# Ranking the experts from all five tiles' counts instead of four, with one expert still chosen early

**Profile.** The page is one execution under the profiler, slowest core; times in us unless marked ns, Lnnn a source line. Parts: engine busy times, 40 slices in busy tenths (PEclk is TensorE's granted clock), DMA queues, the critical chain, the costliest instruction groups (busy, mean ns, idle before and its releaser), DMA issues.

```text
span 1809.0 us, 52101 instructions
## 1 busy us (share of the span) xinstructions
PE 1651.6 (91%) x21069; PEld 976.2 (54%) x21070; DVE 737.6 (41%) x2212; ACT 342.4 (19%) x679; POOL 207.1 (11%) x276
## 2 busy tenths in 40 slices
PE   4999999898899959997999999998999998999977
PEld 1555456467775535553555555554555554555533
DVE  1431427437552773332333433442334333333317
ACT  0002212443110111221222222221122221222200
POOL 0000010110001211110111111110111110111126
PEclk9999999899898969997999999999999999999979
DMA  9624131840756279999889889989999899999994
GB/s 347 248 92 173 47 111 42 270 133 15 201 163 160 105 281 415 375 417 417 318 330 418 335 331 416 418 333 416 399 419 414 333 417 415 417 417 417 418 342 177
DMA packets 170557, 538.67 MB, mean 298 GB/s; under 512 B 24810, under 2 KB 75182, under 8 KB 137732
## 3 DMA queue, kind: packets, MB, share of 16 engines
q1 hardware_dynamic: 144080, 501.34, 71.5%
q0 software_dynamic: 7392, 22.81, 3.5%
q10 hardware_dynamic: 19028, 13.77, 2.4%
HBM read 502.57 MB, written 35.17 MB: 297 GB/s over the span
## 4 chain that ended last, share of the span: by engine, by line
PE 38%; DMA 18%; SPq 5%; DVE 1%; issue 1%; ACT 0%; ACTq 0%; POOLq 0%; POOL 0%; DVEq 0%
PE psum L1960 24%; DMA arena<-in_w_down 17%; PE psum L1968 12%; SPq L1871 3%; SPq L1876 1%; PE psum L1791 1%; PE psum L1775 1%; PE psum L1782 0%; DMA arena<-d_u,arena 0%; DVE arena L1828 0%; DVE arena L1820 0%; DVE arena L1822 0%; DVE arena L1817 0%; ACTq L1950 0%; DVE arena L1833 0%
## 5 line engine op out<-in xcount | busy, mean ns | idle before, releaser
L1960 PE MATMUL psum<-arena 128*32 128x192 f32 (+1 forms) x11904 | 673.9, 384 | 44.2 <-DMA arena<-in_w_up 29.2
L1960 PEld LDWEIGHTS psum<-arena 128*32 128x32 f32 x11904 | 393.7, 111 | 323.6 <-issue 41.0
L1968 PE MATMUL psum<-arena 128*32 128x256 f32 x5952 | 344.9, 382 | 13.1 <-DMA arena<-in_w_down 12.8
L2024 DVE STREAM_TRANSPOSE arena<-psum 128x320 f32<-128x320 f32 (+1 forms) x186 | 83.7, 450 | 557.4 <-PE psum L1960 557.4
L1968 PEld LDWEIGHTS psum<-arena 128*32 128x32 f32 x5952 | 182.0, 110 | 147.8 <-DVE arena L2037 31.9
L1943 ACT ACT_TABLE_LOAD x93 | 119.3, 1283 | 240.7 <-issue 224.1
L1943 ACT ACTIVATE arena<-arena 128x160 f32<-128x160 f32 (+1 forms) x186 | 57.6, 310 | 400.1 <-DVE arena L2029 400.1
L428 PE MATMUL psum<-arena 128*128 128x512 f32 (+1 forms) x320 | 115.1, 521 | 0.7 <-DMA arena<-in_w_in 0.7
L1919 POOL COPY arena<-arena 128x1 uint32 (+1 forms) x94 | 17.1, 181 | 853.4 <-DVE arena L2018 848.6
L1922 POOL DMA_INDIRECT arena<-d_u,arena x94 | 92.1, 980 | 74.0 <-POOL arena L1919 74.0
L428 PEld LDWEIGHTS psum<-arena 128*128 128x128 f32 x320 | 56.9, 190 | 59.0 <-issue 57.3
(11 more groups left out here) (381 smaller groups left out, 1397.9 us busy)
## 6 DMA issues: line engine op xcount, KB each, us to landing
arena<-in_w_up SPq DMA_DIRECT2D x128, 2048.0 KB, 21.8
arena<-in_w_down SPq DMA_DIRECT2D x64, 2048.0 KB, 31.1
arena<-in_w_ada SPq DMA_DIRECT2D x10, 2048.0 KB, 19.4
d_y<-arena ACTq DMA_DIRECT2D x372, 32.0 KB, 5.8
arena<-in_w_in SPq DMA_DIRECT2D x5, 2048.0 KB, 7.7
d_y<-arena SPq DMA_DIRECT2D x1, 10240.0 KB, 33.0
arena<-in_cache_ckv SPq DMA_DIRECT2D x8, 1024.0 KB, 6.0
arena<-d_q SPq DMA_DIRECT2D x32, 144.0 KB, 3.4
```

The costliest lines, as they stand in the source:

```text
L1960: ins = pe.matmul(S[h][c * U:(c + 1) * U, 0:2 * U * (b1 - b0)].rearrange("p (g b j) -> p g b j", g=2, j=U), xT[:, 2 * q + k, :], up[par][q ...
L1968: ins = pe.matmul(Y[c * U:(c + 1) * U, 0:256], hidT[:, n, :], down[par][n // 4][:, n % 4, c * 256:(c + 1) * 256], start=(n == 0), stop=(n ...
L2024: dve.transpose(wide, S[h][:, 0:2 * U * w]).then_inc(s["h_turned"], 1)
```

**Timings so far.**

| what | value |
|---|---|
| time, median of 3 (range) | 1810.81 us (1805.99 to 1815.82) |
| profiled execution, time / span | 1810.8 / 1809.0 us |
| TensorE busy | 1651.6 us (91%) |
| VectorE / ScalarE / GpSimd busy | 737.6 / 342.4 / 207.1 us |
| mean granted TensorE clock | 0.958 |
| DMA | 538.67 MB, mean 298 GB/s |
| TensorE idle in front of the up matmuls (L1960) | 44.2 us, 29.2 of it for the up weights |
| TensorE idle in front of the down matmuls (L1968) | 13.1 us, 12.8 of it for the down weights |
| chain that ended last | TensorE 38%, DMA 18%, SyncE's queue 5% of the span |

**Computes.**

```python
D_MODEL, N_EXPERTS, TOP_K, D_FF = 1024, 32, 4, 1024

def moe(t, p):                                    # t: (640, 1024)
    logits = jnp.einsum('nd,de->ne', t, p['router_w']) + p['router_b']
    vals, idx = lax.top_k(logits, TOP_K)
    wts = jax.nn.softmax(vals, axis=-1).reshape(-1)
    ...
    def expert_block(args):
        e, toks, w = args
        hh = t[toks] @ p['w_up'][e] + p['b_up'][e]            # w_up[e]: 1024 x 2048, 8 MB
        glu = jnp.minimum(hh[:, :D_FF], SWIGLU_LIMIT)
        lin = jnp.clip(hh[:, D_FF:], -SWIGLU_LIMIT, SWIGLU_LIMIT)
        y = (glu * jax.nn.sigmoid(SWIGLU_ALPHA * glu) * (lin + 1.0)) @ p['w_down'][e] + p['b_down'][e]   # 4 MB
        return y.astype(jnp.float32) * w[:, None]
    ...
    out = jax.ops.segment_sum(...)                # each token adds its 4 rows
```

**Patch.** The early part now only finds the largest expert other than expert 0 by four tiles' counts and writes it as the first of the order. A row `boost` puts expert 0 and that expert at ranks 0 and 1; once the counts of all five tiles are there, `boost` is added to them, and all ranks and the rest of the order are worked out from the sum. The two tables of ranks have new contents.

```diff
--- before.py
+++ after.py
@@ -45,8 +45,8 @@
 MAX_UNITS = TOK * TOPK // U + NE + NS - NL
 HOT = MAX_UNITS
 RING_AT = [[43960, 48056, 15288, 11192, 19384, 23480], [31672, 27576, 3000, 7096, 35768, 39864]]
-LONG_RANK = [4, 2, 1, 3, 5, 6, 12, 7, 10, 11, 26]
-SHORT_RANK = [0, 21, 30, 17, 28, 29, 16, 31, 23, 19, 27, 22, 14, 25, 15, 24, 8, 13, 20, 9, 18]
+LONG_RANK = [1, 3, 4, 2, 6, 5, 18, 17, 14, 19, 24]
+SHORT_RANK = [0, 30, 25, 20, 29, 22, 15, 23, 31, 13, 28, 27, 16, 26, 11, 21, 9, 8, 10, 7, 12]
 RING_USED = [64, 80, 48, 48, 48] + [0] * 7
 PARTS = ((0, 5), (5, 8))
 BIAS_AT = 1200
@@ -1345,19 +1345,19 @@
     NR = 1 + 2 * (KMAX - 1)
     o = 23404 + NT * TOPK * HOT
     small = []
-    for n in [NE] * 8 + [NR * NE] * 3 + [KMAX * NL] * 2 + [2 * NS] * 3 + [NE, P, HOT, 2, 2, 2, NR + 1, NR + 1, 2]:
+    for n in [NE] * 9 + [NR * NE] * 3 + [KMAX * NL] * 2 + [2 * NS] * 3 + [NE, P, HOT, 2, 2, 2, NR + 1, NR + 1, 2]:
         small.append(o)
         o += n
     assert o <= 27576
-    key, keyT, above, at_expert, at_rank, per, own_need, own_id = (v.cut(small[i], NE) for i in range(8))
-    pack, placed, placed_row = (v.cut(small[i], NR, NE) for i in range(8, 11))
-    part_of, part_of_i = v.cut(small[11], KMAX, NL), v.cut(small[12], KMAX, NL).bitcast(U32)
-    seg, seg_end, seg_at = (v.cut(small[i], NS, 2) for i in range(13, 16))
-    rep1, rep, half = v.cut(small[16], NE), v.cut(small[17], P), v.cut(small[18], HOT)
-    quarter = v.cut(small[19], 2)
-    quarter_i, rk = v.cut(small[20], 1).bitcast(U32), v.cut(small[20] + 1, 1)
-    need_sum, id_sum = v.cut(small[21], 1), v.cut(small[21] + 1, 1)
-    placed_sum, thr = v.cut(small[22], NR), v.cut(small[23], NR)
+    key, keyT, above, at_expert, at_rank, per, own_need, own_id, boost = (v.cut(small[i], NE) for i in range(9))
+    pack, placed, placed_row = (v.cut(small[i], NR, NE) for i in range(9, 12))
+    part_of, part_of_i = v.cut(small[12], KMAX, NL), v.cut(small[13], KMAX, NL).bitcast(U32)
+    seg, seg_end, seg_at = (v.cut(small[i], NS, 2) for i in range(14, 17))
+    rep1, rep, half = v.cut(small[17], NE), v.cut(small[18], P), v.cut(small[19], HOT)
+    quarter = v.cut(small[20], 2)
+    quarter_i, rk = v.cut(small[21], 1).bitcast(U32), v.cut(small[21] + 1, 1)
+    need_sum, id_sum = v.cut(small[22], 1), v.cut(small[22] + 1, 1)
+    placed_sum, thr = v.cut(small[23], NR), v.cut(small[24], NR)
     need_row, id_row = v.cut(21208, NE), v.cut(21240, NE)
     over = v.cut(21900, KMAX - 1, NT, NE)
     nbi = v.cut(22400, NE).bitcast(U32)
@@ -1634,15 +1634,13 @@
             dve.wait_ge(s["pos_acc"], 1)
             early = S[0][:, (NT - 1) * NE:NT * NE]
             link(dve.scalar_tensor_tensor(key, early, float(U), iota[:, 0:NE], ALU.mult, ALU.subtract))
-            link(dve.memset(key[:, 0:1], 1e6))
-            link(dve.transpose(keyT, key))
-            link(dve.tensor_tensor(above, key, keyT, ALU.is_gt))
-            link(dve.tensor_reduce(rk, above, AX.X, ALU.add))
-            link(dve.tensor_scalar(at_expert, v.const[:, C_RANK:C_RANK + NE], rk[:, 0:1], None, ALU.is_equal))
-            link(dve.transpose(at_rank, at_expert))
-            link(dve.tensor_tensor_reduce(own_id, at_rank, iota[:, 0:NE], 1.0, 0.0, ALU.mult, ALU.add, id_sum))
-            link(dve.transpose(id_row, id_sum.to_broadcast([P, NE])))
-            dve.tensor_copy(v.order[0:1, :], id_row[0:1, :]).then_inc(s["order_ready"], 1)
+            link(dve.tensor_reduce(rk, key[:, 1:], AX.X, ALU.max))
+            link(dve.tensor_scalar(above, key, rk[:, 0:1], None, ALU.is_equal))
+            link(dve.memset(above[:, 0:1], 0.0))
+            link(dve.tensor_tensor_reduce(own_id, above, iota[:, 0:NE], 1.0, 0.0, ALU.mult, ALU.add, id_sum))
+            dve.tensor_copy(v.order[0:1, 0:1], id_sum[0:1, :]).then_inc(s["order_ready"], 1)
+            link(dve.scalar_tensor_tensor(boost, above, 5e5, iota[:, 0:NE], ALU.mult, ALU.subtract))
+            dve.memset(boost[:, 0:1], 1e6)
             dve.memset(pack[:, :, :], 0.0)
             dve.tensor_reduce(rep1, v.ident.rearrange("p (c r) -> p r c", c=4), AX.X, ALU.add)
             link(dve.tensor_copy(quarter_i, v.const[:, C_TOK:C_TOK + 1]))
@@ -1656,10 +1654,20 @@
             weights(NT - 1)
 
             dve.wait_ge(s["pos_acc"], 2)
-            link(dve.tensor_scalar(nbi, S[0][:, NT * NE:(NT + 1) * NE], float(U - 1), None, ALU.add))
-            link(dve.tensor_scalar(nbi, nbi, 5, None, ALU.logical_shift_right))
+            c = S[0][:, NT * NE:(NT + 1) * NE]
+            dve.tensor_scalar(nbi, c, float(U - 1), None, ALU.add)
+            link(dve.scalar_tensor_tensor(key, c, float(U), boost, ALU.mult, ALU.add))
+            dve.tensor_scalar(nbi, nbi, 5, None, ALU.logical_shift_right)
+            link(dve.transpose(keyT, key))
+            link(dve.tensor_tensor(above, key, keyT, ALU.is_gt))
+            link(dve.tensor_reduce(rk, above, AX.X, ALU.add))
+            link(dve.tensor_scalar(at_expert, v.const[:, C_RANK:C_RANK + NE], rk[:, 0:1], None, ALU.is_equal))
+            link(dve.transpose(at_rank, at_expert))
+            dve.tensor_tensor_reduce(own_id, at_rank, iota[:, 0:NE], 1.0, 0.0, ALU.mult, ALU.add, id_sum)
             link(dve.tensor_tensor_reduce(own_need, at_rank, nbi, 1.0, 0.0, ALU.mult, ALU.add, need_sum))
+            dve.transpose(id_row, id_sum.to_broadcast([P, NE]))
             link(dve.transpose(need_row, need_sum.to_broadcast([P, NE])))
+            dve.tensor_copy(v.order[0:1, 1:], id_row[0:1, 1:])
             link(dve.tensor_tensor(per, need_row, v.const[:, C_LEAST:C_LEAST + NE], ALU.max))
 
             mul, off = (v.const[:, C_PART + m * KMAX * NL:C_PART + (m + 1) * KMAX * NL
```

**Estimate beforehand.** The prediction took TensorE and DMA to bound the expert stage in turn, its end set by 30 loads plus DMA idle. From 1810.8 us it took 30 us of idle and added 1.2 us for ranking: 1782 us, range 1765 to 1802.

**Outcome.** The kernel now needs 0.62% less time.

| what | before | after |
|---|---|---|
| median (range), 7 runs each | 1810.57 us (1805.99 to 1815.82) | 1800.76 us (1796.59 to 1825.45) |
| ratio to before, 95% interval | | 0.9938 [0.9922, 0.9953] |
| profiled execution, span | 1809.0 us | 1796.1 us |
| first matmul of the experts | 692.07 us | 691.94 us |
| last down weights landed | 1734.27 us | 1723.96 us |

What follows compares the result with a forecast made beforehand.

Steps and rivals of the forecast that it cites:

- what bounds the stage: Expert stage, about 692 to 1737 us: the sum that counts is 30 loads plus DMA idle.
- who sits where: Expert order: first four groups of three shorts hold 13, 11, 11, 15 units; group openers have 1, 2, 3, 2, 3.
- the idle time before, and so the difference: DMA gaps over the expert stage: about 95 us before, about 60 to 65 after, so about 30 us less.
- the forecast's own sum: Whole kernel: 1810.8 - 30 us of DMA idle + 1.2 us of ranking = 1782 us.
- where the idle time sits: DMA idle after the change: 33 us in the first group, 9 second, 20 fourth, almost none behind.
- the longer ranking: Ahead of the experts, ranking moves behind the fifth tile's counts: 1.8 us, less 0.5 given back, so 1.2 us added.
- The shorter early choice: Early part, ahead of the ranking: being shorter, it gives about 0.5 us back.
- The slower side that was named: First group's extra idle (33 against about 10 us) not won back, middle ranks' counts being wrong: 1835 us; slower 0.05.

**Why the gain was a third of the forecast.**

**What made the kernel faster.** With counts of all five tiles the experts stand where the tables mean them to. The DMA, which carries 30 loads of 12 MB after the first expert matmul, loses 51 us to gaps instead of 62 (by the bytes that it moved, against the 416 GB/s of a full stretch), and the last load lands 10.2 us earlier, counted from that matmul (1032.0 against 1042.2 us). By the busy share of the DMA's engines the gaps are 49 and 56 us, which would leave 3 us of the 10 unexplained; by the bytes the gaps account for all of it.

That the exact counts are enough for the gain, and the new tables without them are not, two runs show. The new code with the old tables (the first long place then has the rows of one expert and the weights of another, with as many units as the old tables give it) took 1801.75 us, 0.9949 of before. By the units counted in its trace, only two short places differ from before: one has 2 units instead of 1, and a later one 1 instead of 2, with which the 9 us of idle time between 1300 and 1450 us are gone. The old code, which counts four tiles, with the new tables took 1809.79 us, 1.0009 of before: its last load landed as early after the first expert matmul as in the changed kernel (1032.1 us), but a unit of 10.4 us stood behind it. What the new tables add to exact counts is not clear of the noise (1800.76 against 1801.75 us).

**Right: what bounds the stage.** The forecast said that the sum that counts is the loads plus the DMA's idle time. In five orders of the experts the landing of the last load, counted from the first expert matmul, less the idle time by the bytes is 980 or 981 us, while idle time went from 49 to 72 us. That alone follows from every order carrying the same bytes at the same rate. What shows that the DMA's gaps, and not TensorE's 93 units alone, set the end is one swap: putting a 3-unit expert into the first group in place of a 1-unit one raised idle time by 21 us and the time by 18 us (1818.83 us), with TensorE no less busy while the DMA stood still and with the same units in all.

**Right at the start, off further on: who sits where.** It was forecast, from unit counts read off the chain, that the first four groups would hold 13, 11, 11 and 15 units, and that the short experts that open the first five groups would have 1, 2, 3, 2 and 3. The trace of the changed kernel (128 up matmuls a unit, counted from one expert's first step to the next one's) has 13, 12, 11 and 14 units, and 1, 2, 2, 2 and 2 in the openers. The loads at the start fit the forecast: they were issued at 749.99, 792.26 and 823.40 us, as 5, 4 and 3 units from one load to the next give. The sorted counts that were taken as six experts of 3 units, six of 2 and thirteen of 1 are five, eight and twelve; the sum of 93 is right. This cost little: idle time in the two groups that were off came out at 8 and 18 us for the 9 and 20 forecast.

**Wrong: the idle time before, and so the difference.** This is the step that failed. The forecast set "about 95 us" of idle time before against "60 to 65" after, and took 30 us off. Measured, it was 62 and 51 us by the bytes (56 and 49 by the share). The forecast itself prices a load among others at 32.1 us (1623.18 to 1655.27 us of the kernel before). With that price for each load, laid one behind the other from their issue times, the kernel before has 71 us of gaps and the changed one 60, which is 11 us less. With 31 us a load it is 97 and 89 us. So the 95 fits a price of 31 us and the 60 to 65 one of 32.1; how either was worked out is not on record. One microsecond a load is 26 to 29 us of idle time that never was, and with one price on both sides, 31, 32.1 or 32.5 us (63 and 54), the difference is 8 to 11 us. With 11 us of idle time and the 0.4 us that the ranking added, the forecast's own sum comes to 1800 us; 1800.76 was measured. The mechanism and its sign were right, its size was about three times too large (30 against 10.5 us).

**Right in place, too large at the start: where the idle time sits.** For after, 33 us were forecast in the first group, 9 in the second, 20 in the fourth and almost none elsewhere. Measured by the share, it is 23 us in the first (up to 828 us), 8 in the second (up to 955), 18 in the fourth (1083 to 1242) and none elsewhere. In the first group the DMA stayed full until about 737 us (a share of 0.70 from 730 to 740 us), 39 us behind the issue at 697.30 us, and not 32.1: about 7 us of what the forecast called idle, by this estimate, went to something else; what it was, was not followed. The first group still pays 19 us more than before for its ten-unit expert. What makes up for it is that no idle time is left behind 1230 us, where before had 9, and 17 us less between 800 and 1230.

**Wrong, and small: the longer ranking.** 1.2 us were forecast to be added ahead of the experts, as the ranking now waits for the fifth tile. From the first step of the early choice to the gather that opens the stage it took 25.75 us in both profiles of the old code and 26.15 to 26.17 in the three of the new one: 0.4 us added. The ranking itself cost what was forecast (its closing step starts 2.95 us behind the fifth tile's counts instead of 1.19, so 1.76 us for the 1.8). The shorter early choice gave back 0.76 us instead of 0.5 (6.78 instead of 7.54 us to those counts), and the two steps behind the ranking, which were not changed, run 0.57 us faster (the last section has the rows).

**The slower side that was named**, the first group's extra idle time not won back because the counts for the middle ranks are wrong, did not come, although some of those counts were wrong. A loss that was not named came in the run of the new tables with four tiles' counts (1809.79 us): one expert of two units stood at the very end, and the 10.4 us of a unit behind the last load took the whole gain.

**What to carry to other kernels.**

Take both sides of a difference in one way: two readings of a trace, or two walks by one rule, and check the rule on the kernel before, whose end is known. Idle time of a queue is read from the bytes that it moved or from its busy share, not from gaps between issues; where many transfers follow each other, an error of 3% in the price of one (31 instead of 32.1 us) becomes a term larger than the gain (26 against 10 us). Where a transfer chain sets the end, an order is worth what it saves in the chain's idle time plus the work left behind its last piece, and choosing that order from incomplete counts can cost as much as the order saves, as it did here with the new tables (10.4 us of work behind the last load).

**What the runs showed of the hardware.**

Two VectorE steps of 33 columns that were not changed ran twice to three times as fast after the change. Timelines of VectorE and GpSimd (start, us, engine, line, operation), before:

```profile
667.74 0.40 DVE L1667 TENSOR_TENSOR arena<-arena 128x33 f32<-128x33 f32 x1
668.17 0.56 DVE L1668 TENSOR_TENSOR arena<-arena 128x33 uint32<-128x33 f32 x1
...
667.57 0.52 POOL L1476 TENSOR_TENSOR arena<-arena 128x160 f32<-128x160 f32 x1
668.17 0.52 POOL L1477 TENSOR_TENSOR arena<-arena 128x160 f32<-128x160 f32 x1
```

After:

```profile
668.38 0.20 DVE L1675 TENSOR_TENSOR arena<-arena 128x33 f32<-128x33 f32 x1
668.61 0.19 DVE L1676 TENSOR_TENSOR arena<-arena 128x33 uint32<-128x33 f32 x1
...
667.03 0.52 POOL L1477 TENSOR_TENSOR arena<-arena 128x160 f32<-128x160 f32 x1
...
666.07 0.46 DVE L1662 TENSOR_TENSOR arena<-arena 128x32 f32<-128x32 f32 x1
...
665.96 0.52 POOL L1475 TENSOR_TENSOR arena<-arena 128x160 f32<-128x160 f32 x1
```

Before, each step ends within 0.05 us of the end of a GpSimd instruction that ran beside it (668.14 and 668.09, 668.73 and 668.69 us); after, GpSimd was done at 667.55, and the steps took 0.20 and 0.19 us instead of 0.40 and 0.56. The changed kernel shows the same the other way round: the ranking's comparison of 32 columns (L1662), which took 0.19 us before (at 659.38 us, with GpSimd idle), takes 0.46 us (666.07 to 666.53) beside a GpSimd instruction that ends at 666.48. No run took the GpSimd work away alone. The Trainium skill, "SBUF — State Buffer", section "Who interferes with whom", says that a VectorE instruction with two inputs in SBUF contends with a GpSimd instruction that reads SBUF, and calls the pair of ports that they share an exclusive lock; these rows agree.

From 1450 to 1720 us, with the queue never empty, the DMA moved 415 to 417 GB/s in every one of these kernels. The Trainium skill, "HBM Reference", section "Specifications (TRN2)", gives about 425 GB/s for a core that streams alone; the trace is 2% under it, and the rows' own small transfers are among its bytes.
